# The mLSTM close split into four parts inside the gate's projection, and a block barrier replaced by data waits

### What is the reference?

```python
            u = hn @ o_w_in[j]
...
            qk = jax.nn.silu(causal_conv(qk, c_conv_w[j], c_conv_b[j]))
            q = qk[..., :C_QK].reshape(bsz, s, C_HEADS, C_DK)
            k = qk[..., C_QK:].reshape(bsz, s, C_HEADS, C_DK)
            li = ig.astype(jnp.float32) + c_b_i[j].astype(jnp.float32)
            lf = jax.nn.log_sigmoid(fg.astype(jnp.float32) + c_b_f[j].astype(jnp.float32))
            yc = mlstm(q, k, v.reshape(bsz, s, C_HEADS, C_DV), li, lf)
            yc = (head_rmsnorm(yc, c_norm[j]) * jax.nn.sigmoid(og.astype(jnp.float32))
                  * jax.nn.silu(z.astype(jnp.float32)))
            mix = yc.astype(h.dtype) @ o_w_out[j]
```

### Which lines change?

The close is done two heads at a time. For each pair of heads there is a root on ScalarE (after gate pieces 21, 25, 29, 29), a close on VectorE (after 21, 25, 29, and ahead of `o_out`'s first piece), and a turn, that is eight transposes with their high and low halves (after gate pieces 29, 30, 31 and `o_out`'s piece 0). The barrier is gone; waits on the data that the engines share stand in its place.

```diff
--- before.py
+++ after.py
@@ -1191,6 +1191,7 @@
         def mlstm_pe(pe):
             li, mrow, msum = ml["row"][0], ml["row"][3], ml["row"][4]
             yield
+            ready(pe)
             pe.wait_ge(S("ml_gates"), n(pe, "ml_gates"))
             rows_out(pe, lambda t: g5[:, 8 * t:8 * t + 8], 8, 0, 0)
             rows_out(pe, lambda t: g6[:, 8 * t:8 * t + 8], 8, 0, T).then_inc(S("ml_rows"), 1)
@@ -1213,6 +1214,9 @@
 
             def second(h):
                 w, v = ml["w"][h % 2], ml["v"]
+                if h == 0:
+                    for c in plans["mlstm"][9:13]:
+                        pe.wait_ge(S(f"set_free{c.slot}"), c.c // 2 + 1)
                 if h:
                     pe.wait_ge(S("ml_y"), n(pe, "ml_y"))
                 pe.matmul(M[:, 2, 0:257], w[:, 0:P], v[:, 0, h, :], start=True, stop=True)
@@ -1230,10 +1234,18 @@
                 second(h)
                 yield
 
-        def mlstm_close_pe(pe):
-            pe.wait_ge(S("tm_ready"), n(pe, "tm_ready"))
-            base = tallies[(pe.engine, "fm_pairs")]
-            return streamed(pe_fm, pe, 16, lambda t, kk: ml["v"][:, t, kk // 2, (kk % 2) * P:(kk % 2 + 1) * P]), base
+        def mlstm_out_pe(pe, base):
+            def turn(j):
+                if j == 0:
+                    pe.wait_ge(S("ml_y"), n(pe, "ml_y"))
+                    base.append(tallies[(pe.engine, "fm_pairs")])
+                pe.wait_ge(S("ml_closed"), j + 1)
+                pe_fm(pe, 16, lambda t, kk: ml["v"][:, t, kk // 2, (kk % 2) * P:(kk % 2 + 1) * P],
+                      pairs=range(2 * j, 2 * j + 2))
+
+            for j in range(3):
+                at_piece(pe, first_piece["mlstm_gate"] + 29 + j, lambda j=j: turn(j))
+            return turn
 
         def layer_at(eng, l, idx, step):
 
@@ -1491,6 +1503,7 @@
             act.activation(ph[:], ple_in[:], ACT.Copy).then_inc(S("p_hi"), 1)
 
         def mlstm_act(act):
+            act.wait_ge(S("conv_done"), plans["mlstm"][7].k)
             for j in range(4):
                 o = ml["qk"][:, 4 * j:4 * j + 4, :]
                 ins = act.activation(o, o, ACT.Silu)
@@ -1533,11 +1546,21 @@
                 second(h)
                 yield
 
-        def mlstm_close_act(act):
-            act.drain()
-            act.activation(t0[:, 0:16], ss[:, 0:16], ACT.Sqrt, bias=epst[:, 0:1], scale=1.0 / 256
-                           ).then_inc(S("rms_ready"), 1)
-            return streamed(act_fm, act, 16, halves["x"], 0, "c_norm")
+        def two_heads(x_, j):
+            return x_[:, 0:16].rearrange("p (t h) -> p t h", h=8)[:, :, 2 * j:2 * j + 2]
+
+        def mlstm_out_act(act):
+            def root(j):
+                act.wait_ge(S("ml_y"), 2 * j + 2)
+                act.activation(two_heads(t0, j), two_heads(ss, j), ACT.Sqrt, bias=epst[:, 0:1], scale=1.0 / 256
+                               ).then_inc(S("ml_rooted"), 1)
+
+            high = lambda j: act_fm(act, 16, halves["x"], 0, "c_norm", pairs=range(2 * j, 2 * j + 2))
+            for j in range(4):
+                at_piece(act, first_piece["mlstm_gate"] + min(21 + 4 * j, 29), lambda j=j: root(j))
+            for j in range(3):
+                at_piece(act, first_piece["mlstm_gate"] + 29 + j, lambda j=j: high(j))
+            return high
 
         def ssd_act(act, l):
 
@@ -1930,18 +1953,26 @@
                 second(h)
                 yield
 
-        def mlstm_close_dve(dve):
-            all_out(dve, "o_out")
-            dve.wait_ge(S("ml_y"), n(dve, "ml_y", 2))
-            dve.wait_ge(S("rms_ready"), n(dve, "rms_ready"))
-            link(dve, dve.reciprocal(rstd[:, 0:16], t0[:, 0:16]))
-            for t in range(NT):
-                for h in range(8):
-                    y = ml["v"][:, t, h, 0:256]
-                    dve.scalar_tensor_tensor(y, y, rstd[:, 8 * t + h:8 * t + h + 1], ml["gate"][:, t, 256 * h:256 * h + 256],
-                                             ALU.mult, ALU.mult)
-            dve.drain().then_inc(S("tm_ready"), 1)
-            return streamed(dve_fm, dve, 16, halves["x"], 0, "c_norm")
+        def mlstm_out_dve(dve):
+            def close(j):
+                dve.wait_ge(S("ml_rooted"), j + 1)
+                link(dve, dve.reciprocal(two_heads(rstd, j), two_heads(t0, j)))
+                c = plans["mlstm_gate"][4 + j]
+                dve.wait_ge(S(f"set_free{c.slot}"), c.c // 2 + 1)
+                for t in range(NT):
+                    for h in (2 * j, 2 * j + 1):
+                        y = ml["v"][:, t, h, 0:256]
+                        ins = dve.scalar_tensor_tensor(y, y, rstd[:, 8 * t + h:8 * t + h + 1],
+                                                       ml["gate"][:, t, 256 * h:256 * h + 256], ALU.mult, ALU.mult)
+                ins.then_inc(S("ml_closed"), 1)
+
+            low = lambda j: dve_fm(dve, 16, halves["x"], 0, "c_norm", pairs=range(2 * j, 2 * j + 2))
+            for j in range(3):
+                at_piece(dve, first_piece["mlstm_gate"] + 21 + 4 * j, lambda j=j: close(j))
+            at_piece(dve, first_piece["o_out"] - 0.5, lambda: close(3))
+            for j in range(3):
+                at_piece(dve, first_piece["mlstm_gate"] + 29 + j, lambda j=j: low(j))
+            return low
 
         def heads16(x_, l=None):
             return x_.unsqueeze(2).to_broadcast([P, 16, 64])
@@ -2295,12 +2326,13 @@
             feed = tail_pe(pe, "gate0", 1, -0.5)
             feed[18] = [lambda: rows_turn_pe(pe, 16)]
             pe_gemm(pe, "mlstm", feed, base[0])
-            handover(pe, "ml_heads")
+            closed = []
+            turn = mlstm_out_pe(pe, closed)
             pe_gemm(pe, "mlstm_gate", between(mlstm_pe(pe), MLSTM_STEPS))
-            feed, laid = mlstm_close_pe(pe)
             base = []
-            feed.update(turns_pe(pe, "o_out", base))
-            pe_gemm(pe, "o_out", feed, laid)
+            feed = turns_pe(pe, "o_out", base)
+            feed[0] = [lambda: turn(3)]
+            pe_gemm(pe, "o_out", feed, closed[0])
             pe.wait_ge(S("p_lo"), 2)
             pe_gemm(pe, "ple1", tail_pe(pe, "o_out", 0, 1))
             laid, base = base[0], []
@@ -2380,10 +2412,9 @@
             feed = tail_act(act, halves["y"], "o_norm", "mlstm", 1, -0.5)
             feed[18] = [lambda: n(act, "fm_full")]
             act_gemm(act, "mlstm", feed)
-            handover(act, "ml_heads")
+            high = mlstm_out_act(act)
             act_gemm(act, "mlstm_gate", between(mlstm_act(act), MLSTM_STEPS))
-            feed = mlstm_close_act(act)
-            feed[0].append(lambda: ple_p_act(act))
+            feed = {0: [lambda: high(3), lambda: ple_p_act(act)]}
             feed.update(turns(4, act_fm, act, KT, halves["y"], 0))
             act_gemm(act, "o_out", feed)
             act_gemm(act, "ple1", tail_act(act, halves["y"], None, None, 0, 1))
@@ -2480,9 +2511,9 @@
             feed = tail_dve(dve, halves["y"], "o_norm", "mlstm", 1, -0.5)
             feed[18] = [lambda: rows_turn_dve(dve, [(gif, 0, 16)])]
             dve_gemm(dve, "mlstm", feed)
-            handover(dve, "ml_heads")
+            low = mlstm_out_dve(dve)
             dve_gemm(dve, "mlstm_gate", between(mlstm_dve(dve), MLSTM_STEPS))
-            feed = mlstm_close_dve(dve)
+            feed = {0: [lambda: low(3)]}
             feed[0].append(lambda: ple_p_dve(dve))
             feed.update(turns(4, dve_fm, dve, KT, halves["y"], 0))
             dve_gemm(dve, "o_out", feed)
```

### Where does the old version spend its time?

One profiled execution on the slowest core, in us unless ns is written; L12 is line 12 of the kernel. 1 busy time (PEld: TensorE's weight loads), 2 busy tenths in 40 slices (PEclk: granted clock), 3 DMA queues, 4 the chain that ended last, 5 costly groups with the idle time before them and its releaser, 6 DMA issues.

```text
span 3608.3 us, 43661 instructions
## 1 busy us (share of the span) xinstructions
PE 3503.9 (97%) x18670; PEld 2997.8 (83%) x18670; DVE 2100.7 (58%) x2167; ACT 1716.9 (48%) x2033; POOL 20.2 (1%) x37
## 2 busy tenths in 40 slices
PE   7999999999899998999999999999999999999999
PEld 6888788878778887888888888888888888888887
DVE  6766657444556856656555555576656555455454
ACT  4643453455445466555434434454645544344343
POOL 1000000000000000000000000000000000000000
PEclk9999999999999999999999999999999999999999
DMA  6454554544455434345555555554435455555554
GB/s 239 182 178 141 197 190 168 192 163 164 164 185 167 171 133 152 136 151 176 189 195 187 189 196 187 190 182 159 138 124 174 141 187 188 197 187 187 196 189 163
DMA packets 88545, 630.89 MB, mean 175 GB/s; under 512 B 10032, under 2 KB 10272, under 8 KB 13216
## 3 DMA queue, kind: packets, MB, share of 16 engines
q1 hardware_dynamic: 85104, 611.75, 48.8%
q0 software_dynamic: 3248, 16.36, 1.3%
HBM read 625.97 MB, written 2.10 MB: 174 GB/s over the span
## 4 chain that ended last, share of the span: by engine, by line
PE 85%; DVE 7%; ACT 4%; DMA 2%; issue 1%; DVEq 0%; POOL 0%; ACTq 0%; POOLq 0%
PE G L542 25%; PE G L534 13%; PE G L536 13%; PE G L535 13%; PE G L544 12%; DVE w_lo L454 3%; ACT w_hi L446 2%; PE G L526 1%; PE G L527 1%; PE G L528 1%; PE M L806 1%; DVE arena L753 1%; PE M L1134 1%; DMA w_raw<-in_s_lru 1%; PE M L1186 1%
## 5 line engine op out<-in xcount | busy, mean ns | idle before, releaser
L454 DVE TENSOR_TENSOR w_lo<-w_raw,w_hi 128x2048 fp32r<-128x2048 f32 (+1 forms) x585 | 1328.2, 2271 | 1295.0 <-ACT w_hi L446 1294.3
L446 ACT ACTIVATE w_hi<-w_raw 128x2048 fp32r<-128x2048 f32 (+1 forms) x585 | 1110.9, 1899 | 1646.4 <-PE G L544 762.3
L542 PE MATMUL G<-x_halves,w_hi 128*128 128x512 f32 x4256 | 1346.0, 397 | 22.0 <-DVE w_lo L454 15.3
L544 PEld LDWEIGHTS G<-x_halves,w_lo 128*128 128x128 f32 x4256 | 800.7, 188 | 188.4
L544 PE MATMUL G<-x_halves,w_lo 128*128 128x256 f32 x4256 | 840.9, 278 | 0.0
L542 PEld LDWEIGHTS G<-x_halves,w_hi 128*128 128x128 f32 x4256 | 651.1, 189 | 26.8 <-issue 14.6
L534 PE MATMUL G<-w_hi,y_halves 128*128 128x512 f32 x1648 | 649.5, 394 | 8.1 <-DVEq L791 4.4
L536 PE MATMUL G<-w_hi,y_halves 128*128 128x512 f32 x1648 | 643.0, 390 | 0.0
L535 PE MATMUL G<-w_lo,y_halves 128*128 128x512 f32 x1648 | 642.9, 390 | 0.0
L534 PEld LDWEIGHTS G<-w_hi,y_halves 128*128 128x128 f32 x1648 | 310.2, 188 | 73.6 <-DVEq L791 4.9
L536 PEld LDWEIGHTS G<-w_hi,y_halves 128*128 128x128 f32 x1648 | 310.2, 188 | 65.2
(11 more groups left out here) (431 smaller groups left out, 2738.7 us busy)
## 6 DMA issues: line engine op xcount, KB each, us to landing
w_raw<-in_s_up SPq DMA_DIRECT2D x176, 1024.0 KB, 4.8
w_raw<-in_s_down SPq DMA_DIRECT2D x88, 1024.0 KB, 4.8
w_raw<-in_s_ssd SPq DMA_DIRECT2D x40, 1024.0 KB, 4.8
w_raw<-in_s_hgrn SPq DMA_DIRECT2D x32, 1024.0 KB, 4.9
w_raw<-in_s_gate SPq DMA_DIRECT2D x32, 1024.0 KB, 4.8
w_raw<-in_s_mlstm SPq DMA_DIRECT2D x32, 1024.0 KB, 4.8
w_raw<-in_s_mlstm_gate SPq DMA_DIRECT2D x32, 1024.0 KB, 4.8
w_raw<-in_s_lru SPq DMA_DIRECT2D x16, 1024.0 KB, 5.3
```

The source lines that it names most:

```text
L446: act.activation(whi[p % SETS][:, 0:n_], raw[p % RAW][:, 0:n_], ACT.Copy).then_inc(S("hi_ready"), 1)
L454: dve.tensor_tensor(wlo[p % SETS][:, 0:n_], raw[p % RAW][:, 0:n_], whi[p % SETS][:, 0:n_].bitcast(F32), ALU.subtract).then_inc(S("lo_ready ...
L542: pe.matmul(o, hi[:, k, f], x2, start=first, stop=False, skip_group_check=True)
L544: mm = pe.matmul(o[:, 0:T], lo[:, k, f], x2[:, 0:T], start=False, stop=last, skip_group_check=True)
```

### How long did it take before?

| what | value |
|---|---|
| median of the runs | 3611.84 us |
| the profiled execution's own time | 3610.1 us |
| its span | 3608.3 us |
| PE busy | 3503.9 us (97%) |
| DVE busy | 2100.7 us (58%) |
| ACT busy | 1716.9 us (48%) |
| chain that ended last | PE 85%, DVE 7%, ACT 4%, DMA 2%, issue 1% |
| granted TensorE clock | 0.99 |

### What was predicted before the run?

TensorE, busy 97% of the span, was taken to bound the kernel. Gains of 10.9 us between gate and o_out and 1.9 us at the barrier sum to 12.8: 3611.8 - 12.8 = 3599 us, range 3593 to 3606.

### Faster or slower?

The edit hardly moved the run time (-0.3%).

The changed kernel took 3598.86 us (median of 8 runs, 3595.39 to 3601.48) beside 3610.23 us for the kernel before (8 runs): a ratio of 0.997, interval 0.9959 to 0.998. That is 11.4 us less (7 to 15 us by the interval). The forecast was 3599 us and a gain of 12.8.

What follows compares the result with a forecast made beforehand.

Steps and rivals of the forecast that it cites:

- The order after the gate: Between gate and o_out: last close ready near 945.3, TensorE waits about 3.3 us, o_out's second piece starts at 946.2, not 956.2.
- The wait for the last head's result: In the gate's pieces: perhaps 0.6 us of TensorE waiting for the last head.
- The step that failed: At o_out's second piece, after a wait of about 3.3 us: 10 us gained, 10.9 us with the 0.9 us of transposes gone.
- the turn that is gone: After o_out's second piece: 0.9 us of transposes no longer follow it, raising the gain from 10 to 10.9 us.
- The barrier: Before the gate: the 4.4 us wait goes, about 2.5 us returns at the rows' transposes, some 1.9 us is left.
- The feared rival: Gate pieces: late weight halves make TensorE wait a few microseconds in several, time about 3613 us; chance within 0.2% 0.13.

### Why was the prediction right, and which term was off?

**The main cause.** TensorE bounds the kernel, and two of its waits came from how the close and the barrier were ordered. Its waits there fell from 16.7 to 6.1 us with its busy time unchanged (3503.9 and 3503.8 us). The stretch with the close, from the last head's sums to the first transposes of the residual, went from 68.5 to 59.3 us (9.2 us gained), the stretch with the barrier from 184.4 to 182.2 us (2.2 us). Together they are 11.4 us, the measured difference of the medians (3610.23 and 3598.86 us). In two further traces of variants that keep this close the second stretch is 59.2 and 59.3 us again.

**Where the 9.2 us come from.** With the close cut into pairs of heads but left wholly after the gate, the stretch took 64.2 us. So about half (4.3 us) is the finer grain, which lets TensorE transpose two heads while VectorE closes the next, and half (4.9 us) is the work done under the gate's products. The prediction did not separate the two.

**The order after the gate was right.** It said that the last gating comes late, behind the added halves and a table load, that the last close ends near 945.3, and that TensorE waits about 3.3 us for it. Measured were a close that ended at 944.98 + 1.67 = 946.7 and a wait of 2.9 us, in a trace whose clock of events stood 1.5 us later at this place. The second piece of the output projection came 955.96 + 1.5 - 947.55 = 9.9 us earlier; 10 was forecast. (The forecast had that piece start at 956.2 before the change. That is the end of the transposes ahead of it as the row gives it, 955.17 + 1.03; its first product starts at 955.96.) The wait for the last head's result was 0.6 us, as forecast.

**The step that failed: the products after the new wait.** The forecast added 0.9 us for the turn that is gone and ended at 10.9 us for the close; the close gave 9.2. It took the piece behind the wait at full speed, and that piece ran its first eight products at 1.2 GHz, 0.43 us apart instead of 0.23, in 3.5 us instead of 1.9. So the low clock costs 1.6 us: 9.9 + 0.9 - 1.6 = 9.2. That is the term the sum left out. With the last turn moved one piece later, both the wait and the low clock went, and the stretch fell by 4.8 us: 2.9 of them are the wait, 1.6 the low clock, and 0.3 were not traced further. The kernel before had paid for a low clock too, but under the sixteen transposes behind its 12.3 us wait (3.68 us, where eight take 1.03 at full speed). The Trainium skill, "TensorE: Matmul & The Clock Gate", section "Back-to-back issue gap", gives N / 1.2 ns between isolated products at the low clock, 427 ns for 512 columns; the trace agrees with 0.43 us.

**The barrier.** The forecast was 1.9 us: 4.4 us of barrier less about 2.5 us of waiting for the gate inputs one step further on, since neither ScalarE's nor VectorE's chain moved. The wait was 2.6 us. Putting the barrier back alone gave 184.3 us in its stretch again, 2.1 us more than without it. The low clock followed both the old and the new wait, so it left this term nearly alone (granted clock 0.50 from 736 to 738 us before, 0.54 from 746 to 748 after). The timed runs with the barrier back cost more, 4.4 us, and can't tell 2 from 4.4; the 2.1 us rest on the traces. With the first steps one piece later the stretch fell to 179.3 us: the gate inputs' chain, not the barrier, held most of this time.

**How much of the hit is luck.** The total was forecast at 12.8 us and measured at 11.4: 0.1 us less for the second piece, 1.6 us less for the low clock, 0.3 us more for the barrier. The forecast time of 3599 us lies within 0.2 us of the measured 3598.86 only because it started from 3611.8 us, a median of three runs that was 1.6 us above the later one of eight. The interval of the gain, 7 to 15 us, could not have shown the missing 1.6 us; the traces do.

**The feared rival did not happen.** Late weight halves in the gate's last pieces would have shown as waits for VectorE's low half (L454). There is none between 700 and 980 us. ScalarE's added 5.1 us and VectorE's close fell into their idle time.

### What carries over to other kernels?

Cutting a serial close into parts pays twice, by overlap among the parts and by hiding them under the bounding engine's stream; the last part still waits for the last input, so put its use as late as the data order allows. In a kernel bound by TensorE, count a wait of some microseconds with what may follow it: here 2.9 us of wait cost 4.8, 1.6 of it in products at the low clock. When a barrier goes, look for the next wait on the same chain first: of 4.4 us only 2.2 came back.

### What did the hardware show beyond that?

The waits of 2.6 us (in the changed kernel and in both variants that kept the steps in place without the barrier) and of 2.9 us (in the changed kernel and in two variants) were each followed by products at 1.2 GHz; waits of 0.6 and 1.1 us in these stretches were not. The length of the wait doesn't decide it alone: elsewhere the same wait was followed by either clock. Behind the changed code TensorE waits for a read-out on ScalarE (L647), 2.98 us until 1053.78 us in the kernel before and 3.10 us until 1046.16 us in the changed one. The windows around it, first before, then changed:

```profile
1052.00:1060.00 8.00, 5.41 (x22) 4.15 (x23) 4.89 (x7) 7.92 (x14) 0.00 (x0) 1.00 0.52 161
```

```profile
1044.00:1052.00 8.00, 5.84 (x18) 4.64 (x19) 4.89 (x6) 7.10 (x13) 0.00 (x0) 0.79 0.50 150
```

With the last turn moved, a wait of 3.05 us there was followed by the full clock again. So a faster kernel in one stretch can meet the low clock in another.

Such spells also make two traces drift apart. The program is the same up to the barrier, and TensorE's waits up to 730 us add up to about 34 us in both, yet the changed kernel's trace came there 3.7 us later. One place where that happens is the window from 448 to 456 us, with a granted clock of 1.00 before (behind a wait of 2.1 us) and 0.79 after (behind one of 2.6 us). In the other direction, the kernel before ran at 0.61 from 1592 to 1600 us, and the changed one at 1.00 from 1586 to 1594 us, which is the same place of the program.

The spread of the runs (6 us for the changed kernel, 3595.39 to 3601.48) goes with the clock too: its two shortest runs, 3595.39 and 3596.20 us, have a mean granted clock of 0.992 and the others 0.990 to 0.991. Of the kernel before, the longest run of the 19 (3614.90 us) has 0.988 and the shortest (3603.98 us) 0.991. What decides in which run the clock falls was not tested.
